# First attention with four projection loads beside it, and the modulation weights in pieces

### What does this kernel compute?

```python
mod = c_act @ ada_w[layer] + ada_b[layer]          # 2048 -> 6 * 2048, for one vector c
sh1, sc1, g1, sh2, sc2, g2 = jnp.split(mod, 6, axis=-1)
u = rms_norm(h, norm_mix_g) * (1.0 + sc1) + sh1
proj = u @ w_in                                    # 2048 -> about 5900 columns
o_fox, o_nsa, o_dil, o_diff = ...                  # four kinds of attention on parts of proj
h = h + g1 * (concatenate([o_fox, o_nsa, o_dil, o_diff]) @ w_out)
u = rms_norm(h, norm_ffn_g) * (1.0 + sc2) + sh2    # and the feed-forward layer follows
```

### Which lines change?

Four loads of `w_in` (10, 11, 3, 6) are hosted instead of two (10, 11); steps 0 to 31 make 12 products each, the next 16 make 9, and the last makes 24. The attention's groups are put in another order, so that the heads that need loads 3 and 6 come late. Chunks 8 to 14 of the modulation are summed beside the dense units, in pieces of 512 KB (two multiply-adds), about two pieces a unit, from three buffers instead of one buffer in two halves of 2 MB; five chunks (not three) are summed in the attention, 40 pieces in all, one per step, with three buffers where there was one. The column sums of these go to the bank of the scores. Tables and compression weights are loaded in parts, between the pieces. The last four transposes for `w_out` move to the end of the attention.

```diff
-N_ADA, N_EARLY, N_FIRST_ADA, N_MID = 24, 17, 8, 3
+N_ADA, N_EARLY, N_MID = 24, 8, 12
...
-GROUP_SEQ = ([(qt, g) for qt in range(TT) for g in (1, 0)] + [(0, g) for g in (2, 3, 4, 5, 6)]
-             + [(1, g) for g in (2, 5, 6, 3, 4)])
+GROUP_SEQ = [(0, 1), (0, 0), (1, 1), (1, 0), (0, 4), (0, 2), (0, 3), (1, 2), (1, 3), (0, 5), (0, 6), (1, 5), (1, 6), (1, 4)]
...
-W_IN_ORDER = (7, 8, 0, 1, 2, 3, 4, 5, 6, 9, 10, 11)
-N_DENSE = 10
+W_IN_ORDER = (7, 8, 0, 1, 4, 5, 2, 9, 10, 11, 3, 6)
+N_DENSE = 8
...
-N_STEPS = N_ATT + 3
-STEP_MM = [12] * 8 + [6] * 16 + [7] * 24 + [8] * 3
+N_STEPS = N_ATT + 4
+STEP_MM = [12] * 32 + [9] * 16 + [8] * 3 + [24]
...
-ADA_COUNT = [(k + 1) * 9 // 2 - k * 9 // 2 for k in range(32)]
...
-MID_PIECE = {(2 * i if i < 12 else 26 + (i - 12) * 18 // 11): i for i in range(8 * N_MID)}
+SLOT_PIECE = [range(k * 56 // 27, (k + 1) * 56 // 27) for k in range(27)] + [range(0)]
+MID_AT = ([*range(0, 8)] + [*range(9, 17)] + [*range(18, 26)] + [*range(33, 41)] + [*range(42, 50)])
+MID_PIECE = {n: 56 + k for k, n in enumerate(MID_AT)}
...
         def ada_piece(i):
 
-            if i < 12:
-                return xn[:, 0, 1024:2048].rearrange("p (k n) -> p k n", n=CH)
-            at = xT_flat[:, 3072:4096] if i < 8 * N_MID else xn_flat[:, 2048:3072]
+            if i < 72:
+                at = arena[:, 12288 + i % 3 * 1024:12288 + (i % 3 + 1) * 1024]
+            elif i < 80:
+                at = arena[:, (0, 1024, 4096)[i % 3]:(1024, 2048, 5120)[i % 3]]
+            elif i < 8 * N_MID:
+                at = (xT_flat[:, 3072:4096], Wb[:, 1, 3 * UNIT:3 * UNIT + 1024], Wb[:, 1, 3 * UNIT + 1024:4 * UNIT])[i % 3]
+            else:
+                at = xn_flat[:, 2048:3072]
...
-            for i in range(N_PIECES):
-                if i:
+            for i in range(3, N_PIECES):
+                if i in (3, 5):
+                    half = (i - 3) // 2
+                    nc.gpsimd.dma_start(cmp_w1[half * DH:half * DH + DH], A["cmp_w1"]).then_inc(s_["w1_in"], 16)
+                if i >= 20 and i % 6 == 2 and i <= 44:
+                    c0, c1 = cuts[(i - 20) // 6], cuts[(i - 20) // 6 + 1]
+                    nc.gpsimd.dma_start(arena[:, 12288 + c0:12288 + c1], A["tabs"][:, c0:c1]).then_inc(s_["tabs_in0"], 16)
...
                     pool.wait_ge(s_["piece_used"], i)
                 else:
-                    pool.wait_ge(s_["cmp_hidden"], 1)
...
+                    pool.wait_ge(s_["piece_used"], i - 2)
...
-                    if slot < len(ADA_COUNT):
-                        ada_run(ADA_COUNT[slot])
+                    for i in SLOT_PIECE[slot]:
+                        ada_pieces(i)
...
+                        if load is not None and load < 8:
+                            for c in range(2):
+                                cs = slice((2 * m + c) * P, (2 * m + c + 1) * P)
+                                ins = mm(bank[:, c * SEQ:(c + 1) * SEQ], w[:, k, cs], x[:, 4 * q + k],
+                                         start=(first and c == 0), stop=last, skip_group_check=True)
...
+                if n == N_ATT + 2:
+                    pe.wait_ge(s_["o_ready"], 2)
+                    pe.wait_ge(s_["pt_ready"], N_ATT)
+                    pe.wait_ge(s_["pv_read"], len(GROUP_SEQ) - 1)
+                    transposes(o, KT // 4, 12)
```

More of the change, by code:

```diff
@@ L78 @@
 GROUP_OF = {p: g for g, r in enumerate(GROUPS) for p in r}
-GROUP_SEQ = ([(qt, g) for qt in range(TT) for g in (1, 0)] + [(0, g) for g in (2, 3, 4, 5, 6)]
-             + [(1, g) for g in (2, 5, 6, 3, 4)])
+GROUP_SEQ = [(0, 1), (0, 0), (1, 1), (1, 0), (0, 4), (0, 2), (0, 3), (1, 2), (1, 3), (0, 5), (0, 6), (1, 5), (1, 6), (1, 4)]
+NSA_FIRST = (4, 2)
 UNIT_ORDER = [(qt, p) for qt, g in GROUP_SEQ for p in GROUPS[g]]
@@ L185 @@
 HOSTED = 4 * N_DENSE
-HOSTED_UNITS = [(i, q, 4) for i in range(2) for q in range(4)] + [(2 + nb, q, 2) for nb in range(4) for q in range(2)]
+HOSTED_LOADS = W_IN_ORDER[N_DENSE:]
+HOSTED_UNITS = [(i, q, 4) for i in range(4) for q in range(4)] + [(4 + nb, q, 2) for nb in range(4) for q in range(2)]
 LAST_HOSTED = HOSTED + len(HOSTED_UNITS)
-N_STEPS = N_ATT + 3
-STEP_MM = [12] * 8 + [6] * 16 + [7] * 24 + [8] * 3
+N_STEPS = N_ATT + 4
+STEP_MM = [12] * 32 + [9] * 16 + [8] * 3 + [24]
 def plan_hosted():
@@ L224 @@
 HOSTED_PE, HOSTED_HIGH, HOSTED_LOW, HOSTED_EVICT = plan_hosted()
-ADA_COUNT = [(k + 1) * 9 // 2 - k * 9 // 2 for k in range(32)]
-ADA_END = [next(k for k in range(32) if (k + 1) * 9 // 2 >= 16 * (m + 1)) for m in range(N_EARLY - N_FIRST_ADA)]
-ADA_SUM_SLOT = {k + 2: N_FIRST_ADA + m for m, k in enumerate(ADA_END)}
-ADA_READ_SLOT = {k + 4: N_FIRST_ADA + m for m, k in enumerate(ADA_END)}
-MID_PIECE = {(2 * i if i < 12 else 26 + (i - 12) * 18 // 11): i for i in range(8 * N_MID)}
+SLOT_PIECE = [range(k * 56 // 27, (k + 1) * 56 // 27) for k in range(27)] + [range(0)]
+MID_AT = ([*range(0, 8)] + [*range(9, 17)] + [*range(18, 26)] + [*range(33, 41)] + [*range(42, 50)])
+MID_PIECE = {n: 56 + k for k, n in enumerate(MID_AT)}
+ADA_END = [next(k for k in range(28) if 8 * m + 7 in SLOT_PIECE[k]) for m in range(7)]
+ADA_SUM_SLOT = {min(k + 2, 27): N_EARLY + m for m, k in enumerate(ADA_END)}
+ADA_READ_SLOT = {min(k + 4, 27): N_EARLY + m for m, k in enumerate(ADA_END[:-1])}
 MID_SUM = {n + 2: N_EARLY + i // 8 for n, i in MID_PIECE.items() if i % 8 == 7}
-FD_ROUNDS, DIFF_ROUNDS = (20, 21, 22, 23), (48, 49)
+FD_ROUNDS = (26, 27, 28, 29)
 def table_of(kind, t, j):
@@ L365, in ada_buf @@
         def ada_buf(i):
-            if i % 2 == 0 and i < N_EARLY or N_EARLY <= i < N_EARLY + N_MID:
-                return ada_acc
-            return ada_tmp[:]
+            if i < 15 and i % 2 or i >= N_EARLY + N_MID:
+                return ada_tmp[:]
+            return ada_acc
         def ada_bank(i):
             if N_EARLY <= i < N_EARLY + N_MID:
-                return TRB
-            return OB if i < N_FIRST_ADA or i >= N_EARLY else TRB + 1
+                return TRB + 1 if i < 15 else SB
+            return OB
         early2 = Wb[:, 1].rearrange("p (k n) -> p k n", n=CH)
@@ L489, in hybrid_blocks @@
             "c_exp", "stat_ready", "root_ready", "norm_ready", "tr_ready", "tr_free",
-            "tabs_in0", "tabs_in1", "w1_in", "early_in0", "early_in1", "early_in2", "early_in3", "early_used", "mem_saved", "piece_in", "piece_used", "gate_exp", "gate_done", "f_abs", "f_ln", "logf_ready",
+            "tabs_in0", "tabs_in1", "w1_in", "ada_in0", "ada_in1", "ada_in2", "ada_in3", "early_used", "mem_saved", "piece_used", "gate_exp", "gate_done", "f_abs", "f_ln", "logf_ready",
             "crow_sum", "crow_ready",
@@ L515, in hybrid_blocks @@
         DIL_AT = [GROUP_END[GROUP_SEQ.index((qt, 0))] for qt in range(TT)]
-        DIFF_AT = [GROUP_END[GROUP_SEQ.index((qt, 6))] + 6 for qt in range(TT)]
+        DIFF_AT = [GROUP_END[GROUP_SEQ.index((qt, 6))] + 5 for qt in range(TT)]
         SB, OBS1 = 2, (5, 7)
@@ L611, in probT @@
         def probT(n):
-            at = xn[:, 1, 1024:2048] if n < 36 else xT_flat[:, 2048:3072]
+            at = xn[:, 1, 1024:2048] if n < 32 else xT_flat[:, 2048:3072]
             return at.rearrange("p (b j k) -> p b j k", b=2, j=2)[:, n % 2]
@@ L1775, in _ @@
         def _(pool):
-            def early_half(n, half):
-                k = slice(half * KT // 2, (half + 1) * KT // 2)
-                return pool.dma_start(early[:, k], A["ada_early"][n, half].rearrange("p (k n) -> p k n", n=CH))
             pool.dma_start(mem_x[:, 0], A["mem"][0:P]).then_inc(s_["mem_in"], 16)
-            for n in range(N_FIRST_ADA + 1):
+            for n in range(N_EARLY):
                 buf, which, _ = early_of(n)
@@ L1789, in _, with piece @@
                     pool.dma_start(buf[:, k], A["ada_early"][n, half].rearrange("p (k n) -> p k n", n=CH))\
[L1790 to L1795, removed]
+                        .then_inc(s_[f"ada_in{which + half}"], 16)
+            def piece(i):
+                src = A["loads"][PLAN["ada_b"][0] + i // 8][:, (i % 8) * 2 * CH:(i % 8 + 1) * 2 * CH]
+                pool.dma_start(ada_piece(i), src.rearrange("p (k n) -> p k n", n=CH)).then_inc(s_[f"ada_in{i % 3}"], 16)
+            n_tabs = A["tabs"].shape[1]
+            a = N_ALIBI * TAB_W
+            cuts = [a + i * TAB_W * 2 for i in range(5)] + [n_tabs]
+            pool.wait_ge(s_["early_used"], 2 * N_EARLY)
+            for i in range(3):
+                piece(i)
             pool.wait_ge(s_["acc_free"], FIRST_ACC["mem"] + 4 + 2)
@@ L1800, in _ @@
             pool.wait_ge(s_["tr_ready"], 16)
[L1801 to L1808, removed]
-            for i in range(N_PIECES):
-                if i:
+            for i in range(3, N_PIECES):
[5 more added lines that the diff above has]
+                    nc.gpsimd.dma_start(arena[:, 12288 + c0:12288 + c1], A["tabs"][:, c0:c1]).then_inc(s_["tabs_in0"], 16)
+                if i == 74:
+                    pool.wait_ge(s_["piece_used"], 72)
```

(131 more changed lines are left out.)

2 lines of the change are left out of this document (removed).

### Where does the old version spend its time?

How to read it: one execution, slowest core, us unless ns; L and a number is a source line. 1 busy time by engine, 2 the same in 40 slices (tenths; PEclk the granted TensorE clock), 3 DMA queues, 4 the chain that set the end, 5 groups by cost and what they waited for, 6 DMA issues and landing times.

```text
span 2599.9 us, 35147 instructions
## 1 busy us (share of the span) xinstructions
PE 2520.6 (97%) x15126; PEld 2030.0 (78%) x15126; DVE 1568.6 (60%) x1843; ACT 1025.7 (39%) x1246; POOL 88.1 (3%) x162
## 2 busy tenths in 40 slices
PE   6999999889899999999999899999999999999999
PEld 3479997767688888888888788887888777777887
DVE  6778884666755555555444665546954454446864
ACT  2033334445443333333333444543654333333332
POOL 0000000000000000000000000001000000000000
PEclk9999999789899999999999999999999999999999
DMA  9988995333366666655555654456655333335654
GB/s 409 427 303 315 349 359 208 123 129 132 135 225 223 229 222 226 226 213 208 179 193 194 251 184 147 177 206 213 226 185 188 125 125 121 127 131 219 253 184 162
DMA packets 77802, 549.44 MB, mean 211 GB/s; under 512 B 8807, under 2 KB 8967, under 8 KB 22737
## 3 DMA queue, kind: packets, MB, share of 16 engines
q1 hardware_dynamic: 56656, 405.36, 43.2%
q0 software_dynamic: 20992, 141.85, 14.4%
HBM read 531.46 MB, written 12.58 MB: 209 GB/s over the span
## 4 chain that ended last, share of the span: by engine, by line
PE 90%; DVE 5%; DMA 3%; ACT 1%; issue 1%; SPq 0%; DVEq 0%; ACTq 0%
PE psum L2138 40%; PE psum L1015 25%; PE psum L2153 7%; PE psum L2211 4%; PE psum L2371 2%; PE psum L2121 2%; DMA weights<-in_loads 1%; DMA xT<-in_loads 1%; PE psum L1143 1%; PE psum L1152 1%; PE psum L1150 1%; PE psum L2193 1%; PE psum L2290 1%; PE psum L2312 1%; DVE arena L2577 1%
## 5 line engine op out<-in xcount | busy, mean ns | idle before, releaser
L1828 ACT ACTIVATE unit_high<-weights 128x1024 fp32r<-128x1024 f32 (+1 forms) x501 | 717.6, 1448 | 1098.7 <-PE psum L2138 612.9
L2533 DVE TENSOR_TENSOR unit_low<-weights,unit_high 128x2048 fp32r<-128x2048 f32 x229 | 524.6, 2291 | 441.3 <-ACT unit_high L1828 440.9
L1388 DVE TENSOR_TENSOR unit_low<-weights,unit_high 128x1024 fp32r<-128x1024 f32 x240 | 289.2, 1221 | 188.8 <-ACT unit_high L1828 188.7
L2138 PE MATMUL psum<-unit_high,z_high 128*128 128x512 f32 x1152 | 290.7, 395 | 1.8 <-DVE arena L2870 1.8
L2138 PE MATMUL psum<-unit_high,z_low 128*128 128x512 f32 x1152 | 284.7, 389 | 0.0
L2138 PE MATMUL psum<-unit_low,z_high 128*128 128x512 f32 x1152 | 284.6, 389 | 0.0
L1015 PE MATMUL psum<-unit_high,z_high 128*128 128x512 f32 x960 | 284.6, 406 | 0.0
L1015 PE MATMUL psum<-unit_high,z_low 128*128 128x512 f32 x960 | 266.9, 394 | 0.0
L1015 PE MATMUL psum<-unit_low,z_high 128*128 128x512 f32 x960 | 263.8, 396 | 1.3 <-DVE unit_low L1388 1.3
L2138 PEld LDWEIGHTS psum<-unit_high,z_high 128*128 128x128 f32 x1152 | 215.8, 190 | 46.4 <-DVE arena L2870 2.2
L2138 PEld LDWEIGHTS psum<-unit_high,z_low 128*128 128x128 f32 x1152 | 216.2, 188 | 45.3
(11 more groups left out here) (405 smaller groups left out, 2817.0 us busy)
## 6 DMA issues: line engine op xcount, KB each, us to landing
weights<-in_loads SPq DMA_DIRECT2D x380, 1024.0 KB, 4.8
arena<-in_ada_early POOLq DMA_DIRECT2D x26, 2048.0 KB, 11.3
xn<-in_loads POOLq DMA_DIRECT2D x44, 512.0 KB, 5.3
weights<-in_ada_early POOLq DMA_DIRECT2D x8, 2048.0 KB, 21.3
xT<-in_loads POOLq DMA_DIRECT2D x12, 512.0 KB, 3.9
gates_kept<-h POOLq DMA_DIRECT2D x12, 512.0 KB, 3.5
arena<-gates_kept POOLq DMA_DIRECT2D x12, 512.0 KB, 8.5
arena<-in_b_rows POOLq DMA_DIRECT2D x10, 512.0 KB, 6.9
```

What stands on the lines that cost most here:

```text
L1388: ins = V.tensor_tensor(ring_lo[:, g % RING, c], ring[:, g % RING, c], unit_hi[:, g % 2, c].bitcast(F32), ALU.subtract)
L1828: return nc.scalar.activation(out_, in_, ACT.Copy, scale=scale)
L2138: ins = mm(psum[:, bank + m, 0:width], xk[:, m * P:(m + 1) * P], w[:, k, 0:width], start=(first and i % 8 in (0, 4) and part == 0), stop=( ...
L2533: V.tensor_tensor(ring_lo[:, g % RING], ring[:, g % RING], unit_hi[:, g % 2].bitcast(F32), ALU.subtract)\
```

### How long did it take before?

| what | before |
|---|---|
| median of three runs | 2599.95 (2597.3 to 2601.08) |
| the profiled execution, its time; its span | 2601.68; 2599.9 |
| TensorE busy, share of the span | 97% |
| VectorE; ScalarE busy | 60%; 39% |
| first dense product; first hosted product; first product of `w_out` after the attention | 157.59; 409.24; 630.86 |
| TensorE busy in 410 to 630, sum of eleven windows of 20 us | 199.07 of 220 |
| clock granted to TensorE in the same windows, mean (1.00 is 2.4 GHz) | 0.875 |
| VectorE busy in the same windows | 134.7 of 220 |
| ScalarE busy in the same windows | 109.3 of 220 |

### Did it help?

Change in run time: -0.32%.

The kernel after takes 2586.92 us, the median of ten runs (2578.83 to 2591.85); the kernel before, over ten runs, 2594.18 us (2588.4 to 2601.08). The ratio is 0.9968, 95% interval 0.9955 to 0.9981: faster by about 7 us, a third of a per cent. The profiled execution of after took 2590.23 us, with a span of 2588.4 us; that of before 2601.68, with a span of 2599.9. The two profiles are thus 11.5 us apart, a few us more than the medians; that of before was slower than any of its ten runs.

The account below looks back on a forecast made before the run. It took TensorE to bound the dense stretch, but not to be at its peak in the attention. Dense 46 us less, 2 us back for late pieces, attention 20 us more: 24 us less, 2576 us, between 2556 and 2602.

Parts of the forecast that it names:

- The attention in about 242 us, 20 more than before: Whole attention: some 220 us of work plus some 22 us of waits and low clock, 242 us in place of 222.
- 22 us of waits and low clock: Attention: TensorE's loss to waits and lower clock expected to stay, 22 us, not the 46 us before.
- 46 us for the 192 products: Attention: TensorE work brought back by the 192 more hosted products, four taking about 0.92 us at full clock.
- The part on the steadier clock: Attention: twelve products a step make TensorE steadier, so it should hold its clock for longer; mean was 0.875.
- VectorE stays below TensorE: Attention: VectorE gains 16 pieces and eight low parts, roughly 45 us on 135, and stays below TensorE.
- The dense stretch 44 us shorter: Dense stretch: eight units of 5.8 us leave it, about 46 us less, with 2 us given back.
- the 2 us: Dense stretch: allowance for pieces landing late, two needed per unit, a landing every 2.9 us.
- The way to a slower kernel: Dense stretch: pieces land every 3.7 us, units take 7.2, costing some 40 us, ending near 2614; chance of slower 0.14.
- No change behind the attention: From `w_out` to the end: the forecast had no change there.

### Why was the forecast right in its direction and too large?

**Main cause of the outcome.** The kernel is faster because 192 products of two loads moved from a stretch where TensorE was at its peak to one where it wasn't: in the profiles the dense stretch lost 39.5 us, and the attention grew by 24.5. That the products are cheap there was shown by leaving 160 of them out: at their price in the dense stretch (0.241 us each) they cost 38.5 us, and without them the kernel was only about 11 us shorter, with the granted clock at 0.50 to 0.54 where it is 1.00 with them. Much of what the change gave was lost again at the end of the attention, where TensorE waits twice for VectorE, 5.61 and 5.37 us: with the last modulation sum read earlier the kernel took 2578.24 us, about 9 us less, and with eight pieces made thin besides (504 of their 512 columns left out, which also takes some 8 us of work off VectorE, so it measures the waits and is no version to keep) 2571.55 us, about 15 us less.

**The forecast was 24 us less; the medians give 7 and the two profiles 11.5.** The 12.5 us that the profiles lack came in three parts: 4.5 us in the dense stretch, 4.5 in the attention and 4.8 behind it, where the forecast had no change; the part ahead of the first dense product gave 1.2 back.

**The attention in about 242 us, 20 more than before: missed, by 4.5 us, and for a reason that wasn't in the sum.** It took 246.0 us. The sum was some 220 us of work at full clock and 22 us of waits and low clock. Worked out in the same way, TensorE's 231.8 busy us at a mean clock of 0.94 are about 218 us of work, and 28 us were lost: 14.2 us idle, and about 14 to the clock. (Its 46 us for the 192 products were 2 us too much by its own 0.92 us for four of them, which makes 44.) The part on the steadier clock held: the mean rose from 0.88 to 0.94, with 1.00 in all seven windows from 450 to 590 us. But the sum left 22 us for waits as a whole and had no term for the end. Of the 14.2 us of idle time, 11.0 are the two waits there, and from 590 to 610 us the granted clock was 0.74. From the last product hosted in step 50, the last step but one, to the first of `w_out` 21.8 us passed, over work of some 8 us (four products with the values, eight transposes, 24 hosted products at 0.227 us, eight short products of the sum). With the last sum read earlier and the eight pieces made thin, which brought both waits under 1 us, the attention took 232.1 us, better than forecast.

**"VectorE stays below TensorE": the step that failed.** As an average it is true: over the attention VectorE was busy 179 of 246 us, 44 more than before where 45 were forecast, and TensorE 232. In the last steps it isn't: each of steps 42 to 49 has a piece, six of the eight a low part as well, and some the finishing of a group, and from 570 to 590 us VectorE was busy 19.03 of 20 us, as long as TensorE. The scaling of the last differential heads stood behind three pieces and two low parts, and TensorE waited 5.61 us for it. With 504 of 512 columns of the last eight pieces left out that wait was 0.95 us and the kernel about 9 us shorter. The Trainium skill, in "Perfetto Trace Analysis", section "Identifying the Most-Contended Engine", takes VectorE's occupancy as a fair measure of how close it is to its limit, and matmul busy time as a poor one for TensorE; this case agrees on both: VectorE's 19.03 of 20 us stood right ahead of the steps in which TensorE waited for it, and with the 160 products left out TensorE still looked 83% busy (16.62 of 20 us) with 72 products in a window that holds 172 in the kernel after. The 179 of 246 us of the whole attention did not show the wait.

**What the prediction did not read in the diff.** The change makes the first product of `w_out` wait until the last modulation sum is read, since the sum now stands in the bank of the scores, which `w_out` fills next. VectorE read it behind two low parts and a group's finish. That cost 5.37 us and a slow start; with only the reading moved ahead of VectorE's other work of that step, the wait was 0.46 us and `w_out` began 5.1 us earlier.

**The dense stretch 44 us shorter (46, less 2 for late pieces): right in kind, the 2 us too small.** It was 39.5 us shorter, 6.5 less than 46. The mechanism named, pieces that land late and hold up the low parts behind them, is in the trace: VectorE waited 25.8 us in all for pieces there, TensorE 5.3 us for low parts, and the eight products behind the longest wait took 3.78 us where others take 1.98. No run took the late pieces away, so this is read from the trace and not shown by an experiment. Its size varies: the profiles of the kernel after and of the four versions of it, whose dense code is the same, have 206.3 to 212.2 us there, and the shortest had no wait at the end of the stretch. The way to a slower kernel, pieces so late that dense units take 7.2 us, did not come about.

**No change behind the attention: 4.8 us longer in the profile.** Part of it is the slow start of `w_out` (3.75 us for eight products that take 1.98 later). In the two versions with the last sum read earlier, where `w_out` waited 0.46 us, the rest took 1970.2 and 1972.5 us; in after and in two versions that kept the wait of 5.37 us (only the pieces thin, and the 160 products left out) it took 1973.0 to 1973.9, and in before 1969.1. The remainder was not isolated. The medians differ by 7.3 us where the profiles differ by 11.5; single executions of each kernel spread over about 13 us.

### What carries over to other kernels?

Work that is moved to a stretch where TensorE waits can cost there a part of its price, here about 0.3 of it, and it can bring the clock back. Add the other engines' work step by step and not over the stretch: here the last steps, with nothing behind them to hide a wait, lost some 12 to 14 us of what the rest had gained. When a sum or a flag that an engine waits for is made on an in-order engine, look at what stands ahead of it in that engine's queue; moving one reading ahead of work that it does not need took 5 us out of the path.

### What did the runs show of the hardware?

A TensorE that is busy by the records may run at half its clock: with 72 and 75 products in 20 us, scores and transposes among them, it was busy for 16.62 and 17.42 us and granted 0.54 and 0.50; with 172 and 161 products in the same two windows of the kernel after it was granted 1.00. Behind the idle 5.37 us ahead of `w_out` the first eight products took 3.75 us, the next eight 2.29 and the next 1.98, so the gap cost more than its length. With a gap of 0.46 us the first eight took 2.06.

The pieces of 512 KB took a median of 5.6 to 6.0 us from issue to landing in the kernels with three buffers, many of them beside DMA engines that were 0.96 to 0.99 busy (the windows from 250 to 350 us of the kernel after). The Trainium skill, in "DMA: Bandwidth & Descriptors", section "Anatomy of one DMA — SWDGE (gpsimd) path", fits 2.0 us plus the bytes at 436 GB/s, which gives an estimate of 3.2 us for 512 KB; the measurement here is nearly twice that, with the engines shared, and it decides.
